# Ten transformer stages on one core: gate broadcast, early weight splits and the first norm's squares reordered

## The edit

Four things change. The products that spread the gate of the down projection stand behind the first row of that sum on TensorE, no longer behind block 9 of 11; ScalarE rounds the first loads of the sum ahead of copying the gate. Inside the decays ScalarE and VectorE split weights up to what the end of rk allows before they go on with the gla decay. The rows of the softmax (`two_rows`) are built at the head of the fox branch, from the same cumulated values, and no longer in the decays. The first norm's sums of squares are taken by ScalarE (Square with an accumulated output, the square root scaled by 1/D) instead of VectorE's statistics, VectorE takes its reciprocals between the sixteen reductions, and the first four loads are split before and among the features.

```diff
--- before.py
+++ after.py
@@ -968,9 +968,9 @@
                     else:
                         block(u, (S, "conv", l, n))
                         block(g, (V, "val", "up", l, n))
-                    if n == 9:
+                for i, _ in enumerate(row_steps(f"down{l}", g_pair, KF, lambda k: V["g", "up", l, k // 2])):
+                    if i == 0:
                         gate_rows(f"down{l}")
-                rows_product(f"down{l}", g_pair, KF, lambda k: V["g", "up", l, k // 2])
                 site(f"down{l}")
 
             def block(at, freed):
@@ -1380,14 +1380,17 @@
                 pair = pair_of[sec]
                 if sec in eps_of:
                     for t in range(TT):
-                        act.wait_ge(*V["spread", sec, t])
+                        if sec != "start":
+                            act.wait_ge(*V["spread", sec, t])
                         go(norm.std[t], norm.square[t] if sec not in LN_SITES else norm.mean_var[t][:, 1:2], ACT.Sqrt,
-                           "std", sec, t, bias=eps_of[sec])
+                           "std", sec, t, bias=eps_of[sec], scale=1.0 / D if sec == "start" else 1.0)
                         act.wait_ge(*V["root", sec, t])
                         for n in range(2):
                             go(norm.y0[:, t, n * 512:(n + 1) * 512], x_tok[:, t, n * 512:(n + 1) * 512], ACT.Identity,
                                "y0", sec, t, n, bias=norm.shift[t] if sec in LN_SITES else 0.0, scale=norm.root[t])
                     for k in range(KD):
+                        if sec == "start" and k in (0, 2, 4):
+                            round_weights(1 + k // 2)
                         act.wait_ge(*V["y32", sec, k])
                         go(pair[0][:, k, :], norm.y32[:, k % 2, :], ACT.Copy, "h_hi", sec, k)
                         if between is not None and k % 2:
@@ -1459,6 +1462,7 @@
                 log_sigmoid(t3, la)
                 go(t3, t3, ACT.Ln, "gla_ln", l, bias=one_col)
                 yield
+                round_weights(limit(end_of[f"rk{l}", 2]))
                 for j in range(2):
                     act.wait_ge(*V["gla_d", l, j])
                     c4 = one.t_a[:, 512 + j * T:512 + (j + 1) * T].rearrange("p (n i) -> p n i", n=4)
@@ -1562,6 +1566,7 @@
                     round_weights(limit(end_of[g]))
                     act.wait_ge(*V["val", "up", l, n])
                     go(g_hi[:, 2 * n:2 * n + 2, :], ffn.cval[n % 2], ACT.Copy, "hi", "up", l, n)
+                round_weights(limit(group_at(f"down{l}", 0)))
                 gate_rows(f"down{l}")
                 site(f"down{l}", KF)
 
@@ -1791,9 +1796,12 @@
 
             act.wait_ge(s_c, 16)
             act.activation(c_row, c_row, ACT.Silu).then_inc(*S("c_act"))
+            act.wait_ge(s_x, 16)
+            for t in range(TT):
+                act.wait_ge(*S.newest())
+                act.activation(norm.y0[:, t, :], x_tok[:, t, :], ACT.Square, accum_out=norm.square[t]).then_inc(*S("square", t))
             act.wait_ge(*V["consts"])
             act.wait_ge(s_in, 32)
-            act.wait_ge(s_x, 16)
             for at in range(n_stages):
                 if at == 0:
                     site("start", 0)
@@ -1867,15 +1875,18 @@
             def cut_weights(upto):
 
                 while cut[0] < len(loads) and group_of.get(cut[0], -1) <= upto:
-                    s = cut[0]
-                    if s in ada_of:
-                        modulate(s, *ada_of[s])
-                    else:
-                        n = group_of[s]
-                        dve.wait_ge(*HI[n])
-                        dve.tensor_tensor(cut_lo[slot_of[n]], raw[s % RAW_SLOTS][:, :, :],
-                                          cut_hi[slot_of[n]].bitcast(F32), ALU.subtract).then_inc(*LO(n))
-                    cut[0] += 1
+                    take_load()
+
+            def take_load():
+                s = cut[0]
+                if s in ada_of:
+                    modulate(s, *ada_of[s])
+                else:
+                    n = group_of[s]
+                    dve.wait_ge(*HI[n])
+                    dve.tensor_tensor(cut_lo[slot_of[n]], raw[s % RAW_SLOTS][:, :, :],
+                                      cut_hi[slot_of[n]].bitcast(F32), ALU.subtract).then_inc(*LO(n))
+                cut[0] += 1
 
             def modulate(s, l, m):
 
@@ -1999,6 +2010,8 @@
                         V.also("h", sec, k - 1)
                     return
                 for k in range(KD + 1):
+                    if sec == "start" and k in (3, 5, 7):
+                        cut_weights(k // 2)
                     if k < KD:
                         dve.wait_ge(*M["turned", sec, 1, k // 2])
                         ts(norm.y32[:, k % 2, :], halves(("turn", sec, k // 2))[:, k % 2, :], gain_of[sec][:, k:k + 1],
@@ -2069,6 +2082,7 @@
                 scan(cum, ones, lf)
                 ts(ncum, cum, -1.0, ALU.mult)
                 yield
+                cut_weights(limit(end_of[f"rk{l}", 2]))
                 log_sigmoid(la, la, t3, t2, "gla_ln", l)
                 ts(la, la, 1.0 / 16.0, ALU.mult)
                 for j in range(2):
@@ -2079,9 +2093,6 @@
                        ALU.subtract, "gla_d", l, j)
                 dve.wait_ge(s_tab, TABLES[f"one{l}"])
                 ts(one.sel[0:36, :, :], heads_of(C1("sel"))[0:36, :, :], 1.0, ALU.mult)
-                for parts, rows in ((one.rows_parts, cum), (one.rows2_parts, ncum)):
-                    two_rows(parts[0:36, :], one.c_parts[0:4, 3 * T:4 * T], one.c_parts[0:4, 4 * T:5 * T], rows,
-                             "fox_cum", l)
                 yield
 
             def retention(l):
@@ -2127,6 +2138,9 @@
                 yield from gated("gla", l, lambda h: vcol(f"gla_g{l}"), one.gg, 4)
 
             def fox(l):
+                for parts, rows in ((one.rows_parts, one.rows), (one.rows2_parts, one.rows2)):
+                    two_rows(parts[0:36, :], one.c_parts[0:4, 4 * T:5 * T], one.c_parts[0:4, 5 * T:6 * T], rows[0:4, :],
+                             "fox_cum", l)
                 yield
                 yield
                 norm_inverse(("fq", l))
@@ -2486,13 +2500,16 @@
 
             for c, value in ((eps_col, EPS), (ln_eps_col, LN_EPS), (one_col, 1.0), (ln_eps4_col, 4 * LN_EPS)):
                 fill(c, value, "consts")
-            cut_weights(-1)
+            for t in range(TT):
+                for _ in range(6 - 4 * t):
+                    take_load()
+                root_of("start", t)
+            cut_weights(0)
             dve.wait_ge(s_in, 32)
-            dve.wait_ge(s_x, 16)
             modulated(0, 0, 16)
             for at in range(n_stages):
                 if at == 0:
-                    site("start", 0)
+                    features("start", pair_of["start"])
                 if at in (0, 2):
                     mixer_one(at // 2)
                 elif at in (1, 3):
```

## The program it belongs to

```python
def hybrid_layer(x, c_act, ...):
    mod = c_act @ w_ada + b_ada
    shift1, scale1, gate1, shift2, scale2, gate2 = jnp.split(mod, 6, axis=-1)
    h = modulate(rms_norm(x, norm1_g), shift1, scale1)
    (rq, rk, rv, rg, gq, gk, gv, glr, gg, fq, fk, fv, ff) = jnp.split(h @ w_in, split_points, axis=-1)
    ret = silu(rg) * head_group_norm(retention(rq, rk, rv), ret_norm_g)   # rq, rk rotated first
    log_a = jax.nn.log_sigmoid(glr @ w_gla_a2 + b_gla_a) / GLA_TAU
    gla_o = silu(gg) * rms_norm(gla(gq, gk, gv, log_a), gla_norm_g)
    fox_o = forgetting_attention(rms_norm(fq), rms_norm(fk), fv, ff + b_fox_f)  # decays by cumsum(log_sigmoid)
    branches = jnp.stack([ret, gla_o, fox_o], axis=2)
    mixed = jnp.sum(sigmoid(h @ w_mg + b_mg) * (branches @ w_br), axis=2) @ w_o
    x = x + gate1 * mixed
    h2 = modulate(rms_norm(x, norm2_g), shift2, scale2)
    u, g = jnp.split(h2 @ w_up, 2, axis=-1)
    y = (jax.nn.silu(causal_dwconv(u, w_conv, b_conv)) * g) @ w_down
    return x + gate2 * y
```

## The kernel as it stood

| quantity | before |
|---|---|
| median of 3 runs | 2331.94 us (2325.91 to 2338.24) |
| profiled execution | 2336.48 us, span 2334.7 us |
| TensorE busy | 2189.7 us (94%) |
| VectorE busy | 1533.3 us (66%) |
| ScalarE busy | 1151.7 us (49%) |
| mean granted TensorE clock | 0.974 |
| read from HBM | 405.83 MB, 174 GB/s over the span |

### One profiled run, no edit

The page is one execution under the profiler, slowest core; times in us unless marked ns, Lnnn a source line. Parts: engine busy times, 40 slices in busy tenths (PEclk is TensorE's granted clock), DMA queues, the critical chain, the costliest instruction groups (busy, mean ns, idle before and its releaser), DMA issues.

```text
span 2334.7 us, 37283 instructions
## 1 busy us (share of the span) xinstructions
PE 2189.7 (94%) x15122; PEld 2014.1 (86%) x15122; DVE 1533.3 (66%) x2046; ACT 1151.7 (49%) x1514; POOL 11.0 (0%) x24
## 2 busy tenths in 40 slices
PE   1899999989899999999999899999999899989998
PEld 1788999987788999988997889977997798869986
DVE  6767687775767677765555786546554875567545
ACT  2545544553545555654443755435443754445443
POOL 0000000000000000000000000000000000000000
PEclk9999999999999999999999999999999999989998
DMA  7556755764556654555554356544554321126550
GB/s 276 216 190 220 241 197 182 232 225 139 202 190 220 236 194 164 193 189 193 184 166 151 121 180 237 186 139 177 194 189 145 119 91 55 55 91 230 187 189 31
DMA packets 109915, 409.30 MB, mean 175 GB/s; under 512 B 12305, under 2 KB 12305, under 8 KB 108209
## 3 DMA queue, kind: packets, MB, share of 16 engines
q1 hardware_dynamic: 107568, 392.22, 49.3%
q0 software_dynamic: 2176, 14.71, 1.7%
HBM read 405.83 MB, written 1.05 MB: 174 GB/s over the span
## 4 chain that ended last, share of the span: by engine, by line
PE 76%; DVE 14%; ACT 5%; issue 3%; DMA 1%; DVEq 0%; SPq 0%; ACTq 0%
PE psum L635 16%; PE psum L636 16%; PE psum L637 16%; PE psum L714 5%; PE psum L715 5%; PE psum L716 5%; DVE cut_lo L1876 2%; DVE work L1820 2%; ACT work L1285 2%; DVE work L1831 2%; DVE work L1827 1%; DMA raw<-in_stream 1%; PE psum L1079 1%; ACT cut_hi L1294 1%; DVE x_tok L1820 1%
## 5 line engine op out<-in xcount | busy, mean ns | idle before, releaser
L1876 DVE TENSOR_TENSOR cut_lo<-raw,cut_hi 128x1024 fp32r<-128x1024 f32 x649 | 780.0, 1223 | 473.1 <-ACT cut_hi L1294 472.1
L635 PE MATMUL psum<-h_hi,cut_hi 128*128 128x256 f32 x3328 | 958.9, 288 | 24.4 <-DVE cut_lo L1876 17.5
L636 PE MATMUL psum<-h_lo,cut_hi 128*128 128x256 f32 x3328 | 948.9, 285 | 0.0
L637 PE MATMUL psum<-h_hi,cut_lo 128*128 128x256 f32 x3328 | 947.8, 285 | 0.0
L1294 ACT ACTIVATE cut_hi<-raw 128x1024 fp32r<-128x1024 f32 x649 | 665.6, 1053 | 479.3 <-PE psum L637 250.8
L635 PEld LDWEIGHTS psum<-h_hi,cut_hi 128*128 128x128 f32 x3328 | 645.2, 194 | 34.4 <-issue 20.0
L636 PEld LDWEIGHTS psum<-h_lo,cut_hi 128*128 128x128 f32 x3328 | 645.1, 194 | 1.0 <-issue 1.0
L637 PEld LDWEIGHTS psum<-h_hi,cut_lo 128*128 128x128 f32 x3328 | 644.3, 194 | 0.0
L714 PE MATMUL psum<-cut_hi,g_hi 128*128 128x512 f32 x656 | 259.4, 395 | 4.6 <-DVE cut_lo L1876 3.0
L715 PE MATMUL psum<-cut_lo,g_hi 128*128 128x512 f32 x656 | 258.0, 393 | 0.0
L716 PE MATMUL psum<-cut_hi,g_lo 128*128 128x512 f32 x656 | 257.9, 393 | 0.0
(11 more groups left out here) (174 smaller groups left out, 1878.8 us busy)
## 6 DMA issues: line engine op xcount, KB each, us to landing
raw<-in_stream SPq DMA_DIRECT2D x745, 512.0 KB, 4.3
work<-in_ln_rows POOLq DMA_DIRECT2D x6, 1024.0 KB, 5.2
work<-in_tab POOLq DMA_DIRECT2D x2, 1664.0 KB, 7.2
work<-in_tabc POOLq DMA_DIRECT2D x1, 1088.0 KB, 6.5
x_tok<-in_x POOLq DMA_DIRECT2D x1, 1024.0 KB, 10.2
work<-in_taba POOLq DMA_DIRECT2D x1, 1024.0 KB, 5.0
out<-x_tok SPq DMA_DIRECT2D x1, 1024.0 KB, 3.9
work<-in_c_row SPq DMA_DIRECT2D x1, 512.0 KB, 3.9
```

What stands on the lines that cost most here:

```text
L635: pe.matmul(out, hi, pair[0][:, k, :], start=first, stop=False)
L636: pe.matmul(out, hi, pair[1][:, k, :], start=False, stop=False)
L637: third = pe.matmul(out, lo, pair[0][:, k, :], start=False, stop=last)
L1876: dve.tensor_tensor(cut_lo[slot_of[n]], raw[s % RAW_SLOTS][:, :, :], cut_hi[slot_of[n]].bitcast(F32), ALU.subtract).then_inc(*LO(n))
```

## A guess before measuring

TensorE is 94% busy over the span, so the gain was bounded by its idle time in three places: 13 us at the start, 7 in the decays, 5 at the gate, 25 in all, giving 2307 us, between 2296 and 2320.

## Measured

About level: a run takes 0.43% less time than it did.

| | before | after |
|---|---|---|
| median | 2333.82 us (2325.17 to 2338.24, 14 runs) | 2323.62 us (2318.5 to 2326.63, 14 runs) |
| span of the profiled execution | 2334.7 us | 2321.1 us |
| TensorE busy | 2189.7 us | 2183.8 us |
| mean granted clock | 0.974 | 0.979 |

The ratio is 0.9957, with a 95% interval of 0.9947 to 0.9968: 10.2 us faster by the medians, under half a per cent. The forecast was a gain of 25 us, and 2323.6 us lies above its range.

What follows compares the result with a forecast made beforehand.

Steps and rivals of the forecast that it cites:

- the start: Start of the kernel: statistics off VectorE's path and earlier splits let rq's products end near 51 us; gain 13 us.
- the decays: Decays of both layers: two splits moved into VectorE's logarithm wait, softmax rows off the chain; 3.5 us a layer, 7 in all.
- the gate: Before block 10, layer 0 alone: TensorE's 6.03 us wait for the gate's diagonal goes, VectorE still owes splits; 5 us.
- The other way that the prediction considered: All three places: late VectorE hands gains back, only 6.5 us stay, earlier splits cost 7 us; 2332 us, no own chance.

## Afterwards

### Why the prediction was wrong

The forecast was 2307 us, a gain of 25: 13 at the start, 3.5 in the decays of each of two layers, and 5 at the gate of the first layer's down projection. The measured gain is 10.2 us (2333.82 to 2323.62), and the start alone carries it: that part gave 9.1 us by itself, and the two others nothing that can be told from noise.

**The start: right in kind, too large.** Taking the first norm's statistics off VectorE and splitting four loads before and among the features, with nothing else changed, made the kernel 9.1 us faster (ratio 0.9961). The forecast expected the products of rq, the first projection, to end near 51 us, and they did (about 50.7 us with this part alone and 51.5 in the whole change, before 65.5). The step that failed was to take TensorE's lead there for the gain. Where TensorE first waits in the values' projection of the retention the lead is 12.4 us, but what it then waits for is a chain: the small product of 48x256, the gla decay, the rotation. ScalarE copies the small product only behind the rounding of the ninth weight load. Before, that rounding waited for TensorE to free a slot and came at 68.60 us. With the start changed the slot was free 14.8 us earlier, but ScalarE waited 7.00 us for the load to land and rounded it at 59.56 us. So the chain started 9.05 us earlier, and the rotation ended 9.05 us earlier. In the trace of the whole change the same load landed 1.7 us sooner, and there the chain started 10.8 us earlier. Letting ScalarE copy the small product ahead of that load changed nothing (2324.57 us), because VectorE has the split of the same load ahead of its part. Why the load lands so late was not isolated.

**The decays: 7 us forecast, none measured.** The step that failed was to take some 4 us of softmax rows on VectorE (3.6 by the trace) as time on the path, and to put two splits for free into VectorE's wait for the logarithm. This part alone gave 2334.26 us against 2334.05 (from 4.2 us faster to 2.8 us slower). Under the rows ScalarE had rounded the four loads that VectorE splits next. Without them VectorE waits 1.36 us for the first rounding, so moving only the rows shortens the way from the fox scan (the cumulated sum for the forgetting attention) to the rotation by 2.2 us, from 18.29 to 16.06. The early splits need roundings that ScalarE makes only behind the same logarithm, so VectorE waits 3.76 us for them, where it had waited 2.35 us for the logarithm, and the way grows again to 17.5. The wait for the logarithm was real; the work put into it was not ready until it ended. Moving the rows alone, without the early splits, was 6.3 us faster than before (interval 3 to 9). The two layers' 4.4 us lie inside that, but how they reach the end is not shown: in that run's trace the first layer's share was gone right behind the rotation, and the second layer gained 4.3 us.

**What the first layer lost besides.** In the changed kernel TensorE's lead shrinks by another 2.6 us right behind the rotation, from 11.5 to 8.9 us. There the granted clock is at its lower level, 1.2 GHz, while TensorE has work. These are three windows that hold the end of the rotation (busy us of PE, PEld, DVE, ACT and POOL, then the granted clock); the first is the changed kernel:

```profile
92.00:101.00 9.00, 4.43 (x19) 3.87 (x19) 8.63 (x12) 1.06 (x1) 0.00 (x0) 0.73 0.20 67
```

This is the kernel with the start alone, and then the kernel before:

```profile
92.00:101.00 9.00, 6.22 (x39) 4.91 (x37) 8.44 (x13) 3.20 (x4) 0.00 (x0) 1.00 0.39 149
101.00:110.00 9.00, 6.21 (x38) 4.90 (x37) 8.45 (x13) 3.20 (x4) 0.00 (x0) 1.00 0.40 162
```

The pair of products behind the rotation takes 1.22 us in the first and 0.70 us in the two others. The wait for the rotation was there in all three (4.57, 2.78 and 2.79 us), but in the last two the clock stayed at its full level through it and behind it. There the lower level had come with an earlier wait of TensorE: in the kernel before at the end of one of 5.73 us and behind it (0.50 from 93.8 to 97.1 us), with the start alone inside one of 9.10 us and behind it (0.50 from 81.4 to 88.0). In the changed kernel it came with the wait of 3.79 us (0.50 from 85.9 to 89.2) and again with the one of 4.57, from 96.2 to 102.8 us. By an estimate from these rows the 5.65 us that TensorE was busy in the last stretch would have taken half as long at the full clock, 2.8 us less, which is about the 2.6 us lost. What brought the clock down a second time was not tried.

**The gate: 5 us forecast, none measured.** The forecast saw that TensorE waited 6.03 us for the gate's diagonal and assumed that, placed later, its products would wait for nothing. They need two PSUM banks (a bank takes one 128x512 result), and behind the first row of the sum the second of these still holds block 9's product, which VectorE multiplies at 492.11 us:

```profile
492.11 0.68 DVE L1828 TENSOR_TENSOR work<-work,psum 128x512 f32<-128x512 f32 x1
```

TensorE waits for it from 488.02 to 492.85 us. With 1.40 us more for a split of block 10 the waits come to 6.2 us, as much as the 6.03 they replace, and the gate's part alone took 2333.33 us against 2334.05. The kernel takes eight such results in turn; the four accumulators of the sum and block 10's two leave only the two of block 9. The Trainium skill's page "PSUM — Partial Sum Buffer", section "Specifications (TRN2)", gives eight banks of 512 FP32 values a partition, and the wait for block 9's bank agrees. The proof is the run of the whole change with the same products behind the fourth row: the wait vanished, nothing came in its place, and the kernel took 2317.33 us, 6.3 us less than with the first row. VectorE was late there, but not so late that rows of the sum had to wait.

**The other way that the prediction considered.** It said that VectorE, late at every place, would hand each gain back as a wait at the next split or rotation, and that splits placed earlier would eat the start's gain as well: 2332 us. Gains handed back as waits are what happened in the decays and at the gate, though at the gate the wait was for a bank. The start's gain was not eaten.

So the main cause of the measured outcome: of three reorderings one started the chain that TensorE waits for 9.05 us earlier and gave 9.1 us; what held the chain there in the trace was a weight load that landed late. The two others exchanged a wait or work for other waits: in the decays for roundings not yet made, which left about 0.7 us of 3.5 a layer, and at the gate for a PSUM bank not yet free and a split, 6.2 us for 6.03.

### What to carry to other kernels

Before work is moved off an engine's path, look at what the other engines do under it: if they prepare its next operand in that time, only the difference is won (here 2.2 of 3.6 us). When a wait is dodged by placing an instruction later, list everything else that it needs at the new place, its output bank too, and place it where all of it is there; here one number, row 4 for row 1, was worth 6.3 us. A lead of TensorE is a gain only as far as the chain that it next waits for has moved as well. When a slot comes free earlier, ask whether the load for it will be there: here the wait for a slot became a wait for a landing.

### What the runs showed of the hardware

A switch of ScalarE's function table costs 1.28 us in the trace and nothing beside it: in the kernel before, Abs ends at 81.25 us, the load of the table runs from 81.27 and Exp starts at 82.56.

```profile
80.62 0.63 ACT L1285 ACTIVATE work<-work 128x512 f32<-128x512 f32 x1 [3.06 <-DVE work L1825]
81.27 1.28 ACT L1285 ACT_TABLE_LOAD   x1
82.56 0.63 ACT L1285 ACTIVATE work<-work 128x512 f32<-128x512 f32 x1
```

The Trainium skill's page "ScalarE: Activation LUTs", section "What ACT_TABLE_LOAD costs", gives about 1283 ns for the load, and the trace agrees (63 loads, 1283 ns in the mean). The further 1380 ns of drain that it states for each switch are not in these rows, and the measurement decides.
